# Hybrid decoder step on one core: where the gate jobs stand between the memory-attention steps

**Profile.** How to read it: one execution, slowest core, us unless ns; L and a number is a source line. 1 busy time by engine, 2 the same in 40 slices (tenths; PEclk the granted TensorE clock), 3 DMA queues, 4 the chain that set the end, 5 groups by cost and what they waited for, 6 DMA issues and landing times.

```text
span 1279.3 us, 20397 instructions
## 1 busy us (share of the span) xinstructions
PE 1233.3 (96%) x7958; PEld 1093.5 (85%) x7958; DVE 702.6 (55%) x1456; ACT 508.9 (40%) x1120; POOL 121.7 (10%) x205
## 2 busy tenths in 40 slices
PE   6999999999999999999989999999999989999998
PEld 5788889988778886788877799888999989999877
DVE  5672444565884223437764344433786644556796
ACT  5552323454674234336643244333344422201430
POOL 0000000000113000000011100000000000467100
PEclk9999999999999999999989999999999999999999
DMA  8432111110005421101221141253523267542233
GB/s 269 149 128 91 35 48 54 34 34 17 24 7 167 163 91 52 34 17 40 56 89 47 58 143 41 89 171 109 176 81 118 89 222 278 195 141 92 70 96 114
DMA packets 106577, 125.73 MB, mean 98 GB/s; under 512 B 10226, under 2 KB 76850, under 8 KB 106098
## 3 DMA queue, kind: packets, MB, share of 16 engines
q1 hardware_dynamic: 91570, 99.39, 24.5%
q10 hardware_dynamic: 11808, 13.37, 3.0%
q0 software_dynamic: 3104, 11.67, 2.5%
HBM read 94.92 MB, written 29.49 MB: 97 GB/s over the span
## 4 chain that ended last, share of the span: by engine, by line
PE 86%; DVE 8%; ACT 3%; issue 2%; DMA 1%; ACTq 0%; DVEq 0%
PE heavy L1084 12%; PE heavy L1086 12%; PE heavy L1085 12%; PE heavy L1110 6%; PE heavy L1112 6%; PE heavy L1111 6%; PE scores L1209 3%; PE attended L1234 2%; PE scores L1590 2%; PE scores L1591 2%; PE scores L1592 2%; PE heavy L1590 1%; PE heavy L1592 1%; PE heavy L1591 1%; PE transposed L1223 1%
## 5 line engine op out<-in xcount | busy, mean ns | idle before, releaser
L1084 PE MATMUL heavy<-h_hi,rc_hi 128*128 128x364 f32 (+1 forms) x456 | 155.1, 340 | 0.0
L1086 PE MATMUL heavy<-h_hi,rc_lo 128*128 128x364 f32 (+1 forms) x456 | 149.7, 328 | 0.0
L1085 PE MATMUL heavy<-h_lo,rc_hi 128*128 128x364 f32 (+1 forms) x456 | 149.7, 328 | 0.0
L1712 ACT ACTIVATE arena<-heavy 128x364 f32<-128x364 f32 (+1 forms) x78 | 36.6, 470 | 146.4 <-PE heavy L1086 140.7
L1084 PE MATMUL heavy<-h_hi,rp_hi 128*128 128x364 f32 (+1 forms) x264 | 89.1, 338 | 2.6 <-DVE rp_lo L2233 1.8
L1084 PEld LDWEIGHTS heavy<-h_hi,rc_hi 128*128 128x128 f32 x456 | 86.0, 189 | 4.6 <-issue 3.6
L816 POOL TENSOR_TENSOR merged<-merged,arena 128x364 f32<-128x364 f32 (+1 forms) x48 | 66.4, 1384 | 224.0 <-DVE arena L2304 222.0
L1085 PE MATMUL heavy<-h_lo,rp_hi 128*128 128x364 f32 (+1 forms) x264 | 86.7, 328 | 0.0
L1086 PE MATMUL heavy<-h_hi,rp_lo 128*128 128x364 f32 (+1 forms) x264 | 86.6, 328 | 0.0
L1085 PEld LDWEIGHTS heavy<-h_lo,rc_hi 128*128 128x128 f32 x456 | 85.9, 188 | 0.0
L1086 PEld LDWEIGHTS heavy<-h_hi,rc_lo 128*128 128x128 f32 x456 | 85.7, 188 | 0.0
(11 more groups left out here) (564 smaller groups left out, 3334.5 us busy)
## 6 DMA issues: line engine op xcount, KB each, us to landing
arena<-kept_tanh SPq DMA_DIRECT2D x24, 544.0 KB, 4.5
rc_whole<-w_in SPq DMA_DIRECT2D x19, 512.0 KB, 4.0
ru_whole<-w_branch SPq DMA_DIRECT2D x24, 256.0 KB, 2.9
rp_whole<-w_in SPq DMA_DIRECT2D x11, 512.0 KB, 4.3
kept_tanh<-arena ACTq DMA_DIRECT2D x40, 136.0 KB, 2.4
out<-arena POOLq DMA_DIRECT2D x20, 256.0 KB, 2.3
gw_whole<-w_in SPq DMA_DIRECT2D x10, 512.0 KB, 5.2
kept_tanh<-arena ACTq DMA_DIRECT2D x28, 182.0 KB, 1.9
```

The source lines that it names most:

```text
L1084: nc.tensor.matmul(out, a_hi, b_hi, start=(x == 0), stop=False)
L1085: nc.tensor.matmul(out, a_hi, b_lo, start=False, stop=False)
L1086: end = nc.tensor.matmul(out, a_lo, b_hi, start=False, stop=(x == len(terms) - 1))
```

**Starting point.**

- runs: 1279.31, 1283.79, 1282.3 us
- profiled execution, own time: 1281.15 us
- its span: 1279.3 us
- TensorE busy (PE): 1233.3 us (96%)
- DVE, ACT busy: 702.6 us (55%), 508.9 us (40%)
- chain that ended last, by engine: PE 86%, DVE 8%, ACT 3%
- prompt steps, about 738 to 830 us: PE busy 88.15 of 92.00 us, granted clock 1.00
- sample steps, about 830 to 905 us: PE busy 72.04 of 75.00 us, granted clock 1.00

**Task.**

```python
h = rmsnorm(x, norm_x); proj = h @ w_in                 # gate logits gl are 3*1024 of its columns
...
mq = rmsnorm(mq.reshape(B, T, M_HEADS, M_DIM), g_qm)    # 4 heads of 128
s = jnp.einsum('bthd,bmhd->bhtm', mq, mem_k) * (M_DIM ** -0.5)   # 256 memory tokens
p = jax.nn.softmax(s, axis=-1)
om = jnp.einsum('bhtm,bmhd->bthd', p, mem_v)
um = (om.reshape(B, T, M_WIDTH) * jax.nn.silu(mz)) @ w_branch[2]
g_a, g_b, g_m = jnp.split(gl, N_BRANCH, axis=-1)
merged = jax.nn.sigmoid(g_a) * ua + jax.nn.sigmoid(g_b) * ub + jax.nn.sigmoid(g_m) * um
y = x + merged @ w_o
```

**Modification.** The 24 gate jobs keep their order. Before, steps hold two, one, two, one, ... jobs: an even step one at x = 0 and one at x = 1, an odd step one at x = 0. After, each of the 8 prompt steps holds two (x = 0 and x = 1), and each of the 8 sample steps one, at x = 1. Of the 24, 16 instead of 12 then stand in prompt steps. The sample jobs are the blocks 1, 2, 0, 1, 2, 0, 1, 2. The sync queue's loads of the weight tiles are placed anew: five instead of four ahead of the key pages 2 and 3, and two instead of three between the pages that follow.

```diff
 def fill_M(s, x):
 
-    k = 3 * (s // 2) + 2 * (s % 2)
-    return [STAGE["M"][k + x]] if x < 2 - s % 2 else []
+    return [STAGE["M"][2 * s + x]] if s < PT else [STAGE["M"][PT + s]] if x else []
...
             for b in range(2):
                 memory_keys(b)
                 memory_values(b)
-            for i in range(2, 6):
+            for i in range(2, 7):
                 load_slot(PA0 + i)
             memory_keys(2)
             memory_keys(3)
...
                 memory_values(b)
                 if b + 2 < NB:
                     memory_keys(b + 2)
-                if b in (2, 4, 6):
-                    load_slot(PA0 + 5 + b // 2)
+                if b in (2, 5):
+                    load_slot(PA0 + 7 + b // 5)
             sp.wait_ge(om_full, PT + NB)
```

**Outcome.** The kernel now needs 0.68% more time.

| | before | after |
|---|---|---|
| runs, median | 1282.3 us (5 runs, 1279.31 to 1283.8) | 1290.85 us (5 runs, 1288.04 to 1293.32) |
| ratio, 95% interval | | 1.0068 [1.0051, 1.0085] |
| profiled execution, own time and span | 1281.15, 1279.3 us | 1292.25, 1290.4 us |

The account below looks back on a forecast made before the run. The prediction took TensorE to bound both halves of the memory attention; added waits of 3.5, 0.8 and 0.9 us less 3.0 us removed made 2.2 us longer, 1284.5 us, range 1279 to 1290.

Parts of the forecast that it names:

- scores behind a block c = 1, two steps: Sample steps b = 0 and 3: scores wait for DVE's late page copy, 1.7 us each, 3.5 us in all.
- the four other steps that load pages: Other page-loading sample steps: copy ends 0.63 us after the page transposes, so about 0.2 us lost each, 0.8 in all.
- first sample step: It loses its job: scores to finished weights take 1.87 us against 1.09 of page transposes, about 0.9 us lost.
- waits of the values taken away: Odd sample steps: values no longer wait for ACT's copy of the transposed weights, 1.8 and 1.2 us, 3.0 saved.
- idle time, sum: Memory attention: 3.5 + 0.8 + 0.9 - 3.0 = 2.2 us longer.
- only TensorE's idle time can be lost: Memory attention: no matmul is removed, so only TensorE's idle time between small steps can be won or lost, at full clock.
- the loads would not be waited for: Loads keep two steps of lead, so no wait for DMA was expected.
- the prompt steps neither win nor lose: Prompt steps: nothing waited at the values, so two jobs instead of one there hide nothing new.
- If every one of the six page copies is as late: Strongest way to slower: all six as late as behind a block c = 1, 6 x 1.7 + 0.9 = 11.1 us of new waits.

**Why the prediction was wrong.**

The forecast was no measurable difference, 1284.5 us, in a range to 1290; measured were 1290.85 us, ratio 1.0068. The main cause is the one the forecast named and undersized. In a sample step TensorE transposes one batch's probabilities, makes the next batch's scores, multiplies the values and transposes key pages for the batch two ahead, which DVE and ACT copy to SBUF. With one gate job in a sample step instead of one or two in turn, the scores have no job ahead of them and wait for these copies. By stretches of the two traces the sample steps are 8.2 us longer than the moved work explains, and TensorE's idle time there grew from 4.20 to 9.12 us.

| term | forecast | measured |
|---|---|---|
| scores behind a block c = 1, two steps | 3.5 us | 4.3 us (2.17 and 2.16) |
| the four other steps that load pages | 0.8 us | 2.7 us (three of 0.55, one of 1.02) |
| first sample step | 0.9 us | 0.9 us (0.89) |
| waits of the values taken away | -3.0 us | -3.0 us |
| idle time, sum | 2.2 us | 4.9 us |
| clock behind the second long gap | none | 1.5 us |
| the same places, start to start, beyond their idle time | none | 1.4 us |
| left over | | 0.4 us |
| memory attention, all | 2.2 us | 8.2 us |

Of the 6.0 us that the sum lacked, 2.7 are waits priced too low, and 3.3 are time that its premise, that only TensorE's idle time can be lost, left out.

- **That the loads would not be waited for, and the prompt steps neither win nor lose: right.** No wait of TensorE there is ended by a transfer, and the four jobs moved into the prompt steps lengthen them by 16.50 us, 4.1 each, with idle time there only 0.6 us longer.
- **That the values' waits go: right**, 3.0 us. But turning the one job to the other place of the step brought waits of the values of 8.1 us, as much idle time in the sample steps (9.3 us against 9.1) and a time that cannot be told from the change's (1290.65 us; its trace lacked the fall of the clock, and the memory attention was 2.7 us shorter). A step has two places that need cover, and the change leaves one of them bare in all eight steps, with a wait in seven, where before one was bare in four.
- **Scores behind a block c = 1, 1.7 us each: the mechanism right, the size 2.17.** After such a job DVE's copy of the pages comes behind ACT's cast and DVE's subtraction for the next weight tile. The forecast took the 2.3 us from the end of the page transposes to the end of DVE's copy, which came out the same (854.51 to 856.79), and subtracted 0.6 for the next transposes and the gaps. But those transposes start before the page transposes end, so only 0.22 of their 0.38 us lay in the wait (to 854.73); the gaps were part of it, and the scores began 0.11 us after the copy. With DVE's copy put ahead of its subtraction, these waits fell to 0.83 us and the kernel took 1287.05 us, 3.8 less.
- **"About 0.2 each" in the four other steps: the term of the sum that was furthest off, 0.8 against 2.7 us.** It took the end of the copies in one step before, 0.63 us behind the page transposes, and let the 0.38 us of the next transposes count in full; measured were 0.55 us in three steps. In the fourth the transposes themselves waited 1.02 us, for DVE to read and free the bank with the gathered rows (`m_sample_tail`), which a job ahead of them had hidden and the forecast did not list.
- **That idle time of TensorE, at the full clock, is all that can be lost: wrong.** Over the memory attention TensorE's busy time grew as well, by 2.7 us (150.82 to 153.54), with no work added. Behind the gap in the fifth sample step the granted clock fell, to a mean of 0.57 over 4 us in one trace of the change and of 0.68 in the other. With 16 matmuls put into that gap it stayed at 1.00 and the memory attention was 1.5 us shorter in the one trace taken; the whole time, 1290.04 against 1291.6 us for the change beside it, lies within the spread.
- **The rest is mostly at the same places.** TensorE counts as busy while its last instruction is still in flight, so idle time understates a wait. In a sample step of the kernel before, the transposes start at 831.15 us (row below) and the scores 0.31 us later, at 831.46; in the step of the kernel after that has the longest wait it took 2.55 us (854.35 to 856.90): 2.24 more, where the idle time is 2.17. Counted so, from start to start, in the two traces, the passes from page transposes to transposes and from those to scores cost 1.4 us more in the eight sample steps than their idle time shows. No run changes this alone, but with the job at the other place, where the passes to the scores are as short as before, the part that neither idle time in the sample steps nor the clock explains fell from 1.8 to 0.3 us. With DVE's copy turned round it was still 1.8. The last 0.4 us stay open. The row of the kernel before:

```profile
831.15 0.38 PE L1527 MATMUL transposed<-t_ident,arena 128*128 128x128 f32 x2
```

- **"If every one of the six page copies is as late", 1290.4 us: the right number by chance.** Only two of the six were late by that chain; the other steps, the clock and the cost beyond idle time made up the rest.

A small copy stood behind an unrelated subtraction because it came later in DVE's program. The Trainium skill states on its page TensorE: Matmul & The Clock Gate (Architectural detail: the array is 16× 32×32, not 1× 128×128) that ACT and DVE are strict FIFO, first in, first out. The trace agrees: the pages were transposed at 854.51 us, DVE stood idle until the cast was done, and the copy began only behind the subtraction, 2.7 us after the start of the page transposes. Turning the two round on DVE moved it to 0.7 us.

**What to carry to other kernels.**

Before moving filler work out of a loop, list every place in one turn of it where the busy engine waits for a copy by another, and count the fillers against the places, not against the time. A wait that never shows may be one that a filler hides: its price is read from when the copy ends in the trace, less only the work that lies wholly behind what the copy waits for, and with nothing taken off for gaps between instructions. Where a filler drags preparation for the next one behind it on the helper engines, the copy that the busy engine needs belongs ahead of that preparation.

**What the runs showed of the hardware that was not expected.**

A gap of 2.2 us in TensorE's work can cost more than itself: behind the one in the fifth sample step the granted clock fell in both traces of the change (0.57 over 4 us in one; 0.68 and 0.89 over two times 4 us in the other), and behind an equal gap 23 us earlier it stayed at 1.00. With the gap filled by work whose result nobody reads, or shortened to 0.83 us, it did not fall, in one trace each. That is not much, since another fall, at 570 to 590 us, came in one trace of the change and not in the other. The Trainium skill says on the page TensorE: Matmul & The Clock Gate (Part 1: The HAM clock gate) that the throttled state is the default and activity releases it; these traces agree in direction.
